# Encoder layer: tokens placed by residue mod 4, accumulator banks copied out singly, w_down loaded in two late parts, and no barrier behind the ConvFFN

**Trace summary.** One profiled execution on the slowest core, in us unless ns is written; L12 is line 12 of the kernel. 1 busy time (PEld: TensorE's weight loads), 2 busy tenths in 40 slices (PEclk: granted clock), 3 DMA queues, 4 the chain that ended last, 5 costly groups with the idle time before them and its releaser, 6 DMA issues.

```text
span 3692.9 us, 57593 instructions; the slowest of 8 cores (3673.6 to 3692.9 us)
## 1 busy us (share of the span) xinstructions
PE 3201.0 (87%) x20364; PEld 1649.9 (45%) x20364; DVE 1844.9 (50%) x2073; ACT 1748.2 (47%) x2610; POOL 530.0 (14%) x319
## 2 busy tenths in 40 slices
PE   1767889998998999878998999899887899799998
PEld 1334475443443444447543444344445744344443
DVE  3424323566775542533466677553343355677732
ACT  3237175554443324728455454332653845454411
POOL 0100030001432010012000233101002100043310
PEclk9989999998999999989999999899998999899999
DMA  8873356122422554154422242356215441224132
GB/s 186 211 191 86 73 126 130 63 80 63 75 41 59 148 161 110 51 111 98 110 79 80 48 78 41 86 160 171 68 40 132 93 120 58 80 35 80 29 109 97
DMA packets 180996, 356.20 MB, mean 96 GB/s; under 512 B 110688, under 2 KB 123504, under 8 KB 174448
## 3 DMA queue, kind: packets, MB, share of 16 engines
q1 hardware_dynamic: 161568, 241.61, 22.2%
q0 software_dynamic: 18576, 109.78, 16.9%
q10 hardware_dynamic: 576, 1.12, 0.1%
HBM read 377.45 MB, written 76.40 MB: 123 GB/s over the span
## 4 chain that ended last, share of the span: by engine, by line
PE 70%; DMA 8%; DVE 7%; issue 5%; ACT 5%; SPq 3%; POOL 0%; DVEq 0%; ACTq 0%; POOLq 0%
PE ps L623 24%; PE ps L646 10%; PE ps L597 8%; PE ps L493 7%; PE ps L533 5%; PE ps L575 4%; PE ps L509 4%; PE ps L590 4%; PE ps L511 3%; ACT exp L735 2%; PE ps L480 2%; DMA w_down<-w_down 1%; DMA v_rows<-v_rows_b 1%; DVE sums L985 1%; DMA w_ada<-w_ada 1%
## 5 line engine op out<-in xcount | busy, mean ns | idle before, releaser
L623 PE MATMUL ps<-hT,w_up 128*128 128x512 bf16 x4224 | 918.2, 381 | 5.8 <-ACTq L402 4.9
L623 PEld LDWEIGHTS ps<-hT,w_up 128*128 128x128 bf16 x4224 | 414.2, 98 | 509.1 <-issue 15.7
L735 ACT ACTIVATE exp<-ps 128x448 bf16<-128x448 f32 (+7 forms) x864 | 416.2, 523 | 241.1 <-PE ps L511 213.1
L646 PE MATMUL ps<-w_down,gT 128*128 128x512 bf16 x1860 | 419.3, 387 | 32.8 <-DMA w_down<-w_down 32.8
L597 PE MATMUL ps<-hT,w_gate 128*128 128x512 bf16 x1536 | 353.6, 383 | 26.3 <-DVE sig L1071 17.8
L985 DVE COPY sums<-ps 128x512 f32<-128x512 f32 x192 | 119.2, 683 | 503.1 <-PE ps L533 503.1
L1147 POOL TENSOR_TENSOR gT<-t_gate,t_val 128x896 bf16<-128x896 f32 (+1 forms) x132 | 308.6, 2353 | 398.7 <-DVE t_gate L1105 366.5
L493 PE MATMUL ps<-hT,w_qk 128*128 128x512 bf16 x1536 | 337.4, 382 | 17.3 <-DVE v_rows_b L946 13.2
L646 PEld LDWEIGHTS ps<-w_down,gT 128*128 128x128 bf16 x1860 | 183.8, 100 | 255.2 <-issue 50.6
L779 ACT ACTIVATE squares<-ps 128x1024 bf16<-128x1024 f32 x96 | 98.2, 1023 | 417.6 <-PE ps L646 313.1
L829 ACT ACTIVATE t_gate<-ps,spt 128x1024 f32<-128x1024 f32 x132 | 158.8, 1204 | 249.7 <-POOL gT L1147 162.0
(11 more groups left out here) (179 smaller groups left out, 4473.9 us busy)
## 6 DMA issues: line engine op xcount, KB each, us to landing
w_up<-w_up POOLq DMA_DIRECT2D x66, 512.0 KB, 5.2
x_merge<-x SPq DMA_DIRECT2D x48, 512.0 KB, 4.3
x<-x_merge SPq DMA_DIRECT2D x48, 512.0 KB, 2.6
x<-x SPq DMA_DIRECT2D x48, 512.0 KB, 3.6
y<-x SPq DMA_DIRECT2D x48, 512.0 KB, 5.2
table<-tab SPq DMA_DIRECT2D x24, 741.0 KB, 4.7
x_next<-x SPq DMA_DIRECT2D x32, 512.0 KB, 4.6
w_qk<-w_qkv POOLq DMA_DIRECT2D x6, 2048.0 KB, 15.0
```

The costliest lines, as they stand in the source:

```text
L623: i = pe.matmul(bank(4 * half + tcn), lhsT=wup[u % 3][:, half * 1024 + k * 128:half * 1024 + k * 128 + 128], rhs=hT[:, k * S + tcn * 512:k ...
L646: i = pe.matmul(bank(2 * (q % 3) + hf), lhsT=gT[:, k * S + q * 128:k * S + q * 128 + 128], rhs=w, start=(k == 0), stop=(k == 21))
L735: act.activation(out=expb[gi % NEXP][:, 0:col], in_=bank(b, 0, col), func=AF.Exp, scale=0.125).then_inc(s_free[b], 1)
```

**Old kernel.**

- time, median of 3 runs: 3704.74 us (3704.51 to 3708.92)
- profiled execution: 3694.45 us, span 3692.9 us
- TensorE busy: 3201.0 us, 87% of the span
- VectorE, ScalarE, GpSimd busy: 50%, 47%, 14%
- w_up products, L623: 918.2 us busy, 5.8 us idle before them
- dilation-4 value products, L533 v_mid: 768 of 64 columns 53.4 us, 768 of 48 columns 49.9 us
- outer taps, 1920 and 127 elements: about 2.2 us and 0.34 us each
- gap at the end of a sequence, 1351.8 to 1358.7 us: TensorE busy 0.51 us

**Reference program.**

```python
# x: 24 sequences of 2048 tokens x 1024; one layer; D_FF 2816
h = rms_norm(x, g_mix_pre) * (1 + sc1) + sh1
qa, ka, va, qb, kb, vb, ga, gb = split(h @ w_in)          # 8 heads of 64 in each branch
qa, ka = rope(qa), rope(ka)
ya = mixture over dilation d in (1, 4, 16) of softmax attention to tokens t + j*d, |j| <= 64,
     weighted by the softmax denominators                  # "mixer A"
yb = 2-D neighbourhood attention on a 32 x 64 grid, 8 x 16 window, bias rpb   # "mixer B"
x = x + gt1 * rms_norm((sigmoid(ga) * (ya @ w_branch_a) + sigmoid(gb) * (yb @ w_branch_b)) @ w_out, g_mix_post)
h = rms_norm(x, g_ffn_pre) * (1 + sc2) + sh2
u = h @ w_up
u = conv_w[0] * u[t-1] + conv_w[1] * u[t] + conv_w[2] * u[t+1] + conv_b       # along tokens, per channel
val, gate = split(u)
x = x + gt2 * rms_norm((gelu(gate) * val) @ w_down, g_ffn_post)
```

**Change tried.** Tile p now holds the residue RES[p] = 4 (p mod 4) + p div 4, so a bank holds the tokens of one residue mod 4. A dilation-4 unit then lies in one bank, and its value product is one instruction. Mixer A's groups are ordered: two far (dilation 16) groups, the mid (dilation 4) groups of banks 0 and 1, all near groups, and then far and mid of bank 2, far and mid of bank 3. VectorE copies each bank when its last group is done. In mixer B the reordering to grid order moves from the final product to that copy. The convolution's neighbours now lie 512 columns away, and the taps are split into eight operations instead of five. w_down's first part has 16 blocks, and the remaining 6 are loaded as 4 (when the block before the last is through) and 2. The next sequence's norms 10 and 11 share one token tile, so that none follows the last tile; the barrier there is dropped, and TensorE waits for the last outputs bank by bank.

```diff
+RES = tuple(4 * (p % 4) + p // 4 for p in range(16))
 def a_groups():
...
-            units4.append(((2, c * 4 + k), (c * 128 + i0, ((512, 4), (1, n))), 4 * n, (256 + i0 - 32 * k + 16, ((64, 4), (1, n))),
-                           [(b, n * b, n, (c * 128 + i0, ((1, n),))) for b in range(4)]))
-    return [units16[i:i + 4] for i in range(0, 16, 4)] + [units1[i:i + 2] for i in range(0, 16, 2)] + [units4[i:i + 2] for i in range(0, 16, 2)]
+            units.append((2, b * 4 + k, b * 4 + k, (b * 512 + i0, ((128, 4), (1, n))), 4 * n, (256 + i0 - 32 * k + 16, ((64, 4), (1, n))),
+                          [(b, 0, 4 * n, (i0, ((128, 4), (1, n))))]))
+        mid.append([units[0:2], units[2:4]])
+    return far[0:2] + mid[0] + mid[1] + [near[i:i + 2] for i in range(0, 16, 2)] + far[2:3] + mid[2] + far[3:4] + mid[3]
+DONE = [[max(i for i, g in enumerate(groups) if any(piece[0] == b for unit in g for piece in unit[6])) + 1 for b in range(4)] for groups in GROUPS]
+RDEN_AT = ((4, 6, 8, 10), (1, 4, 6, 8))
-DN0 = 14
+DN0 = 16
+NEXT_LN = [(q,) for q in range(10)] + [(10, 11)] + [(q + 1,) for q in range(11, 15)] + [()]
-HALVES = ((0, 896), (896, 2048))
+HALVES = ((0, ((1536, 2), (1, 512))), (512, ((1, 1024),)))
 def pe_v(pe, s, mixer):
...
+            if s and mixer == 0 and r < 8 and b < 6:
+                pe.wait_ge(s_y1, s * 16 - (0, 2, 1)[b // 2])
-    def dve_copies(dve, s, mixer, h):
+    def dve_copy(dve, s, mixer, h, b):
-        dve.wait_ge(s_pv, group_index(s, mixer, (h + 1) * NG[mixer]))
+        dve.wait_ge(s_pv, group_index(s, mixer, h * NG[mixer] + DONE[mixer][b]))
...
-        for b in range(4):
-            dve.tensor_copy(out=sums[h % 2][:, b * 512:(b + 1) * 512], in_=bank(b)).then_inc(s_free[b], 1)
+        if mixer == 0:
+            out, in_ = tap(sums[h % 2], S, b, [(128, 4), (512, 4), (4, 32)]), bankap(b, 0, [(128, 4), (32, 4), (1, 32)])
+        else:
+            out, in_ = sums[h % 2][:, b * 512:(b + 1) * 512], bank(b)
+        dve.tensor_copy(out=out, in_=in_).then_inc(s_free[b], 1)
 def dve_mixer(dve, s, mixer):
...
-            dve_copies(dve, s, mixer, h)
-            if h:
-                dve_att(dve, s, mixer, h - 1)
+            for b in range(4):
+                if h and b == 1 - mixer:
+                    dve_att(dve, s, mixer, h - 1)
+                dve_copy(dve, s, mixer, h, b)
 def dve_taps(dve, u, half):
...
+        tap_on(w2, 1536, 1920, 128)
+        tap_on(w2, 1920, 2047, 1)
+        tap_on(w2, 0, 512, 512)
+        tap_on(w0, 512, 1536, 0).then_inc(s_right, 1)
+        dve.wait_ge(s_right, 6 * u + 3 * half + 1)
+        tap_on(w0, 1, 128, 1920)
+        tap_on(w0, 128, 512, 1536)
+        tap_on(w0, 1536, 2048, 1024).then_inc(s_right, 1)
+        tap_on(w2, 512, 1536, 1024).then_inc(s_right, 1)
 def pool_ffn(pool, s):
...
-        pool_times(pool, u)
-        pool.wait_ge(s_gT, 2 * (s * 22 + 22))
-        pool.dma_start(out=wdn1[:], in_=wdn_d.ap()[:, DN0 * D:22 * D]).then_inc(s_wdn1, 16)
+        for k0, k1_, done in ((DN0, DN0 + 4, 21), (DN0 + 4, 22, 22)):
+            if done == 22:
+                pool_times(pool, u)
+            pool.wait_ge(s_gT, 2 * (s * 22 + done))
+            pool.dma_start(out=wdn1[:, (k0 - DN0) * D:(k1_ - DN0) * D], in_=wdn_d.ap()[:, k0 * D:k1_ * D]).then_inc(s_wdn1, 16)
 # every engine's program, behind the ConvFFN of a sequence
-            n += 1
-            barrier(pe, "pe", n)
```

More of the change, by code:

```diff
@@ L26, in _rope_tables @@
     s = np.sin(ang).astype(np.float32).T
-    order = (16 * np.arange(128)[None, :] + np.arange(16)[:, None]).reshape(-1)
+    order = (16 * np.arange(128)[None, :] + np.array(RES)[:, None]).reshape(-1)
     COS = np.tile(np.concatenate([c, c]), (8, 1))[:, order]
@@ L35, in _band_tables @@
     i = np.arange(128)
-    tq = (16 * (np.arange(16)[None, :] - 4) + np.arange(16)[:, None]).reshape(-1)
+    tq = (16 * (np.arange(16)[None, :] - 4) + np.array(RES)[:, None]).reshape(-1)
     t1 = np.abs(i[:, None] - tq[None, :]) <= 64
@@ L102, in a_groups @@
 def a_groups():
-    units16, units1, units4 = [], [], []
-    for r in range(16):
-        units16.append(((0, r), (r * 128, ((1, 128),)), 128, (512, ((1, 128),)), [(r // 4, 0, 128, ((r % 4) * 128, ((1, 128),)))]))
+    far, near, mid = [], [], []
+    for b in range(4):
+        far.append([(0, p, RES[p], (p * 128, ((1, 128),)), 128, (512, ((1, 128),)), [(b, 0, 128, (p % 4 * 128, ((1, 128),)))])
+                    for p in range(4 * b, 4 * b + 4)])
     for m in range(16):
@@ L111, in a_groups @@
         n = i1 - i0
-        units1.append(((1, m), (i0, ((128, 16), (1, n))), 16 * n, (i0 - 8 * m + 4, ((16, 16), (1, n))),
-                       [(b, 4 * n * b, 4 * n, (i0, ((128, 4), (1, n)))) for b in range(4)]))
-    for c in range(4):
+        near.append((1, m, m, (i0, ((128, 16), (1, n))), 16 * n, (i0 - 8 * m + 4, ((16, 16), (1, n))),
+                     [(b, 4 * n * b, 4 * n, (i0, ((128, 4), (1, n)))) for b in range(4)]))
+    for b in range(4):
+        units = []
         for k in range(4):
@@ L135, in b_groups @@
             nq = (c1 - c0) * nr
-            groups.append([((0, cb * 4 + kb), (c0 * 32 + r0, ((32, c1 - c0), (1, nr))), nq, (B_AT[B_KIND[cb], B_KIND[kb]], ((1, nq),)), pieces)])
+            groups.append([(0, cb * 4 + kb, cb * 4 + kb, (c0 * 32 + r0, ((32, c1 - c0), (1, nr))), nq, (B_AT[B_KIND[cb], B_KIND[kb]], ((1, nq),)), pieces)])
     return groups
@@ L142 @@
 NG = (len(GROUPS[0]), len(GROUPS[1]))
+DONE = [[max(i for i, g in enumerate(groups) if any(piece[0] == b for unit in g for piece in unit[6])) + 1 for b in range(4)] for groups in GROUPS]
+FIRST = [min(i for i, g in enumerate(GROUPS[1]) if g[0][0] == order) for order in range(3)]
+RDEN_AT = ((4, 6, 8, 10), (1, 4, 6, 8))
 LOOK = 3
 NEXP = 6
-DN0 = 14
-HALVES = ((0, 896), (896, 2048))
+DN0 = 16
+NEXT_LN = [(q,) for q in range(10)] + [(10, 11)] + [(q + 1,) for q in range(11, 15)] + [()]
+HALVES = ((0, ((1536, 2), (1, 512))), (512, ((1, 1024),)))
 PROJ_BANKS = (6, 7, 2, 3, 4, 5, 0, 1)
@@ L337, in build @@
     wup = [at("w_up%d" % i, 32768 + 4096 * i, [128, 2048], BF16) for i in range(3)]
-    g2t = at("g2", 45056, [128, D], F32)
-    wdn0 = at("w_down0", 49152, [128, DN0 * D], BF16)
+    g2t = at("g2", 180224, [128, D], F32)
+    wdn0 = at("w_down0", 45056, [128, DN0 * D], BF16)
     gT = at("gT", 77824, [128, 22 * S], BF16)
@@ L393, in build @@
     s_x1st, s_xf = [sem("x1_stored%d" % i) for i in range(6)], [sem("x1_loaded%d" % i) for i in range(2)]
-    s_upv, s_ctr, s_left, s_right = sem("up_ready"), sem("conv_centre"), sem("conv_before"), sem("conv_done")
+    s_upv, s_ctr, s_right = sem("up_ready"), sem("conv_centre"), sem("conv_done")
     s_gelu, s_gT = sem("gelu_ready"), sem("gT_ready")
@@ L416, in x_tile @@
     def x_tile(s, q):
-        return bass.AP(x_d, (s * S + q) * D, [[16 * D, 128], [1, D]])
+        return bass.AP(x_d, (s * S + RES[q]) * D, [[16 * D, 128], [1, D]])
     def y_tile(s, q):
-        return bass.AP(y_d, (s * S + q) * D, [[16 * D, 128], [1, D]])
+        return bass.AP(y_d, (s * S + RES[q]) * D, [[16 * D, 128], [1, D]])
     def xsrc(s, which, q):
@@ L503, in pe_scores @@
             pe.wait_ge(s_tab[h % 2], 16 * (s * 4 + h // 2 + 1))
-        if mixer == 1 and e == 0 and i in (4, 12):
-            pe.wait_ge(s_kc, (s * 4 + hp) * 2 + i // 8 + 1)
+        if mixer == 1 and e == 0 and i in FIRST[1:]:
+            pe.wait_ge(s_kc, (s * 4 + hp) * 2 + 3 - FIRST.index(i))
         col = 0
-        for (order, block), queries, nq, (m0, mdims), pieces in GROUPS[mixer][i]:
+        for order, block, _, queries, nq, (m0, mdims), pieces in GROUPS[mixer][i]:
             keys = (kt[hp], k1[hp % 2], k4[hp % 2])[order]
@@ L520, in pe_weighted @@
             pe.wait_ge(s_vb[hp], 16 * (s + 1))
-        if mixer == 1 and e == 0 and i in (0, 4, 12):
-            pe.wait_ge(s_va[(i + 4) // 8][hp % 2], (64 if i == 12 else 16) * (s * 2 + hp // 2 + 1))
+        if mixer == 1 and e == 0 and i in FIRST:
+            order = FIRST.index(i)
+            pe.wait_ge(s_va[order][hp % 2], (16, 16, 64)[order] * (s * 2 + hp // 2 + 1))
         ex = expb[group_index(s, mixer, n) % NEXP]
         col = 0
-        for (order, block), queries, nq, mask, pieces in GROUPS[mixer][i]:
+        for order, _, block, queries, nq, mask, pieces in GROUPS[mixer][i]:
             v = (v16[hp % 2], v1[hp % 2], v4[hp % 2])[order] if mixer else vb
@@ L619, in pe_ffn @@
                     if u:
-                        pe.wait_ge(s_right, 4 * (u - 1) + 2 * half + c + 1)
+                        pe.wait_ge(s_right, 6 * (u - 1) + 3 * half + 2 * c + 1)
                     for tcn in (2 * c, 2 * c + 1):
@@ L626, in pe_ffn @@
         for q in range(3):
-            pe.wait_ge(s_right, 4 * (s * 22 + 21) + q + 1)
+            pe.wait_ge(s_right, 6 * (s * 22 + 21) + (1, 3, 4)[q])
             if q == 0:
@@ L635, in pe_ffn @@
                               rhs=wdn0[:, k * D + hf * 512:k * D + hf * 512 + 512], start=(k == 0), stop=False)
```

(74 more changed lines are left out.)

**Estimate beforehand.** TensorE is busy for most of the span, so only its waits and attention A, where ScalarE is as busy, can give time: 34 + 36 - 15 + 15 = 70 us less, cut a little: 3640 us, range 3602 to 3680 us.

**Outcome.** The edit saved 1.2% of the run time.

| | before | after |
|---|---|---|
| time | 3704.6 us (median) | 3658.2 us (mean of 3653.9 and 3662.6) |
| ratio after to before | | 0.9875 (0.9846 to 0.9905) |
| span, mean over cores | 3683.8 us | 3641.7 us |

The kernel became faster by 1.25%, about 46 us.

What follows compares the result with a forecast made beforehand.

Steps and rivals of the forecast that it cites:

- Loading more of w_down early removes the wait, 12 us in each of two sequences and 10 us in the third: End of the ConvFFN: w_down blocks loaded about 14 us earlier should remove TensorE's first wait, 34 us in all.
- The barrier saved and the doubled norm lost cancel: End of sequences: the barrier costs 6.9 us twice, the two-norm tile stalls about 6.5 us twice; net nothing.
- One product instead of four takes 20 us a sequence off TensorE in attention A, and 12 us of it reach the end: Attention A, dilation-4 units: merging saves TensorE about 20 us; ScalarE remains, so about 12 us a sequence return, 36 us.
- The dilation-4 groups, wanted first and loaded last, cost 5 us a sequence: Attention A: dilation-4 values, wanted after two groups, land about 5 us after their late loads; minus 15 us in all.
- Attention B gains 5 us a sequence from early copies: Attention B: it loses most of its share, about 21 us, of the bank-copy waits; 15 us counted in all.
- The convolution's eight operations might lengthen its loop: ConvFFN gate-to-product loop: about 1 us longer; if 2.5 us, 66 blocks cost 80 us, about 3720 us; slower 0.10.

**Why the prediction was right in sum and wrong in its terms.**

The forecast was 3640 us; the change measured 0.9875 of 3704.6 us, about 3658 us. **The gain comes from two places. At the end of the ConvFFN, four blocks of w_down loaded early (with all late blocks loaded behind gT as before, the three stages grew by 19.3 us and the kernel took 3673.7 us) and the dropped barriers (12.8 us of TensorE's waiting are gone) shortened the stages. The attention stages fell by 22.2 us in all, 10.4 us of it in attention B of sequence 0. The main cause of the missing gain is the token tile that carries two norms: with one norm per tile the kernel took 3630.8 us, and the mean span was 21.9 us shorter than with the change as made.**

- *Loading more of w_down early removes the wait, 12 us in each of two sequences and 10 us in the third.* Right in mechanism. TensorE's wait for w_down fell from 32.8 to 7.5 us, and sequence 2 gained 12.8 us. In sequence 0 the fourth token tile began 46.9 us after the first w_down product instead of 55.0 us, so 8 us were gained there and not 12. With both late parts loaded as late as before, the three w_down stages grew by 5.6, 7.3 and 6.4 us.
- *The barrier saved and the doubled norm lost cancel.* This step failed. The barrier's side was right: TensorE waited 6.4 us at each of the two barriers and no longer does. The stall was put at 6.5 us; it measured 11.43 and 11.16 us, and the next tile lost 2.5 and 1.2 us more, in sequence 0 at half the clock. What the forecast left out is SyncE's queue, which works in order: the load for the second norm waited until the first norm's rows were made, a store stood behind it and had to land, and only then came the load of the x1 rows. The residual sum waited 4.15 us for them, and the second norm stood behind the sum. Without these 4.15 us the stall would have been about 7.3 us, by estimate. In sequences 0 and 1 this ate what the early load and the barrier had given: the stages changed by +0.7 and -0.4 us, and by -11.3 and -10.0 us when the doubled norm was undone. The Trainium skill, "TensorE: Matmul & The Clock Gate", section "What's actually happening", says that the array is throttled by default and that activity releases it, with 1.2 and 2.4 GHz as the two states. The trace agrees, with a granted clock of 0.50 in the 5.2 us after the stall.
- *One product instead of four takes 20 us a sequence off TensorE in attention A, and 12 us of it reach the end.* This step failed. The 20 us fit the busy times before, 65 to 70 ns for a product of 48 or 64 columns. But a short product is recorded with 192 ns, and these spans overlap, so neither figure is what one more product costs: eight of them let the next instruction start after 0.22 us, two merged ones after 0.19 us. TensorE's busy time in the stage fell by 0.74 us. Splitting the product again cost attention A 0.4, 3.2 and 4.4 us, 8.0 us where 36 were forecast for merging, and the mean span 1.9 us. The Trainium skill gives (398 + N) / 2.4 ns for the latency of one product of N columns at the full clock, in "TensorE: Matmul & The Clock Gate", "Single matmul latency". By that the estimate for 64 columns is 192.5 ns, and the trace agrees with 192 ns; but the profile models where a product ends, so only the starts are measured.
- *The dilation-4 groups, wanted first and loaded last, cost 5 us a sequence.* Right: TensorE's waits for keys and values at the opening rose from 19.7 to 35.7 us, 5.3 us a sequence, and with the near groups put first attention A fell by 5.9, 5.9 and 5.5 us, though that order also finishes one bank two groups earlier in each head. In that run the three stages lie 28.0 us below those of the kernel before (7.9, 8.7 and 11.4 us); splitting the product again cost 8.0 us in another. That the other 20 us come from copying banks early is argued from ScalarE's shorter idle time (15.9 us instead of 24.1 us in sequence 1, at the same 111 us of work) and was not tested.
- *Attention B gains 5 us a sequence from early copies.* Wrong in place. Sequence 1 gained nothing (+0.2 us) and sequence 2 gained 1.1 us. Over the whole span TensorE waited 20.3 us less for bank copies but 13.5 us more for ScalarE's exponentials. One cause is shown: the product of the head before was put between the first and the second copy, where it waits 2.20 us for ScalarE and holds the other three back. With it behind the copies, those stages fell by 4.1 us each. The 10.4 us of sequence 0 go with a wait that the forecast did not count: there alone TensorE waited 10.5 us for VectorE's modulation steps, which stood behind four copies and a product of 4.0 us; that wait fell to 0.7 us. With the product moved behind the copies it was 4.9 us and the stage was still shorter, so the wait is one part of the gain and not proven to be all of it.
- *The convolution's eight operations might lengthen its loop.* They didn't reach the end: the w_up stages went from 306.2 to 305.7 us.

The sum lay within the range, though most terms gave less than forecast: attention A and B together 22 us where 36 were forecast, and the end of the ConvFFN 12 us net, with 4 us in the value projections behind it, where 34 were forecast. That it came no further off is in part luck. About 6 us came where nothing was forecast, 4 of them in the projections of sequence 0, and within attention A a merging worth 8 us instead of 36 was made up for in part by some 20 us that the forecast had not named.

**What to carry to other kernels.**

Price a short product by the distance between the starts of its neighbours, not by its recorded span; and price two pieces of work in one slot by every in-order queue that they pass, that of the engine issuing the loads too. Copying results out early paid in attention B of sequences 1 and 2 only when nothing that waits stood between the copies in the same engine's order. When an order of work is changed, change the order of the loads that feed it.

**What the runs showed of the hardware.**

- Copying a bank of 128 x 512 f32 out of PSUM into places 16 bytes apart took VectorE 1.08 us, against 0.68 us into contiguous places. The product that had done the reordering before fell from 3.99 to 2.29 us; over 24 heads of mixer B the four copies cost about 1.6 us a head more and the product 1.7 us less. The rows (both kernels, groups of instructions, whole span):

```profile
L985 DVE COPY sums<-ps 128x512 f32<-128x512 f32 x192 | 119.2, 683 | 503.1 <-PE ps L533 503.1
L995 DVE TENSOR_TENSOR att_b<-sums,rden 64x2048 bf16<-64x2048 f32 x24 | 95.9, 3994 | 0.8 <-issue 0.2
```

```profile
L1015 DVE TENSOR_TENSOR att_b<-sums,rden 64x2048 bf16<-64x2048 f32 x24 | 54.9, 2287 | 56.6 <-ACT rden L768 56.6
```

- Products of 48 and 64 columns, each with its own weight load, follow each other here nearly as fast as long ones do: eight of them, 448 columns, in 0.22 us, next to 0.19 us for the same columns in two.
